# A hybrid backbone step on eight cores: attention's context and band tiles in turn, masks over partly masked blocks only, and another order of loads and matmuls in the prologue

## The chip, the cores and the metric

The kernel runs on the 8 cores of one Trainium2 chip, the same program on each, with no exchange between them. The time is in device microseconds (us) of the slowest core. Cores 0 to 3 take one latent sequence of 1024 tokens each (with a cached context of 512 keys), cores 4 to 7 take four prompts of 256 tokens each, packed as 1024 tokens. The kernel before takes 1342.61 us (median of 3 runs, 1341.64 to 1343.84).

## The reference, cut to what matters

Two layers (DEPTH = 2), model width 1024. A layer computes a modulation from a conditioning vector, an input projection, three branches (windowed attention, a bidirectional linear recurrence, a convolution module), their gated merge, an output projection with LayerNorm, and a convolutional feed-forward part with LayerNorm. What the change touches:

```
mod = silu(cond) @ w_mod + b_mod            # shift, scale, gate, twice
h   = x * (1 + scale1) + shift1
q, k, v, xb, xc = split(h @ w_in)           # q: 8 heads of 64, k and v: 2 heads
q, k = rope(q), rope(k)                     # latent tokens
s = concat([q @ k_ctx.T, where(|i - j| <= 128, q @ k_band.T, -1e30), sink])
attn = softmax(s) @ [v_ctx, v_band]         # queries in blocks of 128
```

A query block j meets the key blocks j-1, j and j+1. In block j no pair is further apart than 127 tokens, so nothing is masked there; in blocks j-1 and j+1 one triangle is masked. On cores 4 to 7 a prompt of 256 tokens is two blocks: a neighbour block is either wholly allowed or wholly masked.

## The kernel before, in words

Channels lie on partitions and tokens on the free axis. `xT` and `hT` hold x and h in eight channel chunks, and most operations work on one half `th` of 512 tokens. Five engines each run a program of their own, written out by hand (`pe_program`, `act_program`, `dve_program`, `pool_program`, `sp_program`); they meet in semaphores that count events. PSUM has eight banks of 128x512 f32; `banks.turn8` hands them out in rotation, and `pe_bank` makes TensorE wait until the last contents of a bank were read.

**Weights** go through four slots of `wsl` in the fixed order of `weight_tiles`: mod 0 to 3, win 0 to 2, mod 4 to 11, and so on. All are loaded by one queue, GpSimd's (POOL), from f32 in memory to bf16. `pool_use(name)` issues loads up to three tiles past `name`; each waits until the tile that held its slot is used up (`w_end`).

**Prologue.** SP loads x in eight blocks of 128 tokens. TensorE transposes each (two groups of four, copied out by ScalarE (ACT) and VectorE (DVE)), then computes mod 0 to 3 with 128x1 matmuls. From them VectorE makes scale and shift (`dve_mod_a`), and ScalarE makes all sixteen pieces of h (`act_first_h`, 8 chunks for each half). POOL issues mod 0 to 3, the two rope tables, the mask table (128x2816 f32 in memory), then win 0 to 2 and the recurrence's weights `lruw`. After the last piece of h SP issues the loads of the cached keys (`ck`).

**Input projection** (`pe_attn_in`). Twenty groups of eight 128x512 matmuls: for each half `th` the ten chunks kA, v, q0 to q3, xb0 to xb3. Tile win 0 holds kA, v, q0, q1; win 1 holds q2, q3; win 2 holds xb0 to xb3. ScalarE copies kA, v and xb out, VectorE applies the rotation to kA and q (`dve_rope`), reading q's banks. Transposes of k, v and the cached keys follow.

**Attention** (`pe_attn`). Eight rounds a layer: a pair of heads c (0 to 3) times a half th (0, 1). A round has nine tiles, first the four context tiles (128 keys by 512 queries), then five band tiles (one key block by 1, 2 or 3 query blocks; 11 blocks a round). For a tile TensorE computes the scores of two heads into a pair of banks (two pairs in turn); for a band tile it adds the mask by a matmul of the identity with the mask table over all the tile's columns; ScalarE takes the exponential of both heads into one of six `pt` buffers, and five tiles later (`LAG`) TensorE multiplies by the values into one of three O banks. After odd tiles a quarter of a modulation tile (8 matmuls of 128x1) is put in. At a round's end VectorE adds the sink and copies out for each head, takes one reciprocal and multiplies. In both layers the tiles stand in this order, and in both the mask is added over whole tiles.

After the last round TensorE runs the recurrence stage, whose gate matmuls need `xlb`, which VectorE casts only after its last attention work and `dve_mod_b`.

Of the kernel before, what the change touches and what calls it, by code (L numbers as in the profile page):

```python
# [9 lines left out]
AF = mybir.ActivationFunctionType  # L10
# [44 lines left out]
MASK_OFF = {}  # L55
_m = 0
for _th in range(2):
    for (_kb, _jl, _jh) in band_tiles(_th):
        MASK_OFF[(_th, _kb)] = _m
        _m += 128 * (_jh - _jl + 1)  # L60
MASK_COLS = _m
# [148 lines left out]
def build_program():  # L210
# [225 lines left out]
    h_ok = sig("h_ok")  # L436
    pre_act = sig("pre_act")
# [61 lines left out]
    for c in range(4):  # L499
        for th in range(2):  # L500
            tl = [("ctx", kc, 0, 0) for kc in range(4)] + [("band",) + bt for bt in band_tiles(th)]
# [51 lines left out]
    def pe_win(pe, l, cname, ths=(0, 1), turn=banks.turn):  # L553
# [4 lines left out]
        for th in ths:  # L558
            ps = pe_bank(pe, ("win", l, cname, th), turn())
            for kc in range(8):  # L560
                pe.wait_ge(h_ok, (l, 0, kc, th))
# [23 lines left out]
    def pe_scores(pe, l, gi):  # L585
# [11 lines left out]
        else:  # L597
# [3 lines left out]
            mo = MASK_OFF[(th, kb)]  # L601
            for e_ in range(2):
                pe.matmul(ps[:, e_, 0:n], kT[own[e_], ver[e_], kb * 128:(kb + 1) * 128], qT[own[e_], c, jl * 128:(jh + 1) * 128],
                          start=True, stop=False)
            for e_ in range(2):
                ins = pe.matmul(ps[:, e_, 0:n], identb[:], maskb[:, mo:mo + n], start=False, stop=True)
# [275 lines left out]
    def pe_program(pe):  # L882
        banks.again()
        for tb in range(8):
            for half in range(2):
                pe.wait_ge(ld["ident"], 0)
                pe.wait_ge(xin_in[tb], 0)
                ps = pe_bank(pe, ("xt", tb, half), banks.turn())
                for q in range(4):
                    c = half * 4 + q  # L890
                    ins = pe.transpose(ps[:, q * 128:(q + 1) * 128], XIN[tb][:, c * 128:(c + 1) * 128], ident[:])
                ins.then_inc(grp, ("xt", tb, half))
        for l in range(DEPTH):
            if l == 0:
                for j in range(4):
                    pe_mod(pe, 0, j)
# [79 lines left out]
    def act_first_h(act):  # L976
        act.wait_ge(mod_ok, (0, "A"))
        for th in range(2):
            act.wait_ge(by_dve, ("xt", 4 * th + 3, 1))
            act.wait_ge(by_act, ("xt", 4 * th + 3, 0))  # L980
            for c in range(8):
# [3 lines left out]
    def act_attn_in(act, l, th):  # L985
        act.wait_ge(grp, ("win", l, "kA", th))
        act.activation(kraw[:, tsl(th)], PG(("win", l, "kA", th)), AF.Copy).then_inc(by_act, ("win", l, "kA", th))
        act.wait_ge(grp, ("win", l, "v", th))
# [931 lines left out]
```

## Time and profile before

| | |
|---|---|
| median of 3 runs | 1342.61 us (1341.64 to 1343.84) |
| profiled execution, its own time | 1339.8 us |
| its span, slowest core (core 2) | 1338.2 us |
| spans of the eight cores | 1330.7 to 1338.2 us |
| TensorE busy | 1175.3 us, 88% of the span |
| VectorE busy | 815.8 us, 61% |
| ScalarE busy | 705.3 us, 53% |
| GpSimd busy | 212.3 us, 16% |
| TensorE's share of the chain that ended last | 69% |

The span runs from the first to the last instruction of the core; the execution's own time is 1.6 us longer. Busy shares are means over stages of different kinds: in the first 67 us TensorE is busy in about a quarter of the time, later mostly above 90%. Matmuls overlap, so the start of one to the start of the next is the measure of what it takes; in rows with a count the number after the start is the time that the whole row covers. Projection matmuls of 128x512 follow each other at 0.219 us.

### The profile page before, as it was taken

To read this page: it belongs to the slowest core of one execution; us is meant where nothing else is said; L and a number is where in the kernel's file an instruction comes from. 1 tells how busy PE (TensorE), PEld (TensorE's weight loads), DVE (VectorE), ACT (ScalarE), POOL (GpSimd) and SP (SyncE) were. 2 spreads that over 40 slices of the span, in tenths; PEclk is the share of its full clock that TensorE was granted. 3 is DMA by queue.
4 is the path that set the end of the run, shared out by engine and by line. 5 is a ranking of instruction groups with operands and counts; after the bars stand their busy time and mean duration, and the time that the engine had idled before them with its cause. 6 is when DMAs were issued, how large, how long until landed. Compare 5 with 4: busy or idle time off the path is not lost.

```text
span 1338.2 us, 18890 instructions; the slowest of 8 cores (1330.7 to 1338.2 us)
## 1 busy us (share of the span) xinstructions
PE 1175.3 (88%) x6469; PEld 537.9 (40%) x6578; DVE 815.8 (61%) x1145; ACT 705.3 (53%) x852; POOL 212.3 (16%) x239
## 2 busy tenths in 40 slices
PE   3298869989997899999997887998999799999994
PEld 3143334434443344444443333443444334444443
DVE  2083665766655887771279575675654688786144
ACT  2317657766236665442363775775623666553253
POOL 1231010010000133340015001010000023333000
PEclk8598989999998899999999998998999899999997
DMA  9989941551783066557058982345096315543002
GB/s 209 157 119 221 164 76 36 106 113 30 153 183 75 1 104 113 95 92 119 2 109 103 243 130 53 75 95 114 2 209 137 63 27 111 108 84 65 1 12 115
DMA packets 66892, 134.59 MB, mean 101 GB/s; under 512 B 11568, under 2 KB 46832, under 8 KB 62960
## 3 DMA queue, kind: packets, MB, share of 16 engines
q0 software_dynamic: 45328, 95.10, 44.0%
q1 hardware_dynamic: 21472, 38.28, 9.9%
q8 instruction: 55, 0.90, 0.3%
q14 instruction: 37, 0.30, 0.1%
HBM read 204.40 MB, written 14.71 MB: 164 GB/s over the span
## 4 chain that ended last, share of the span: by engine, by line
PE 69%; DVE 12%; issue 7%; DMA 6%; ACT 6%; DVEq 0%; POOL 0%; ACTq 0%; POOLq 0%
PE ps L141 69%; ACT sb_arena L147 4%; DVE sb_xT L150 4%; DMA sb_wsl<-w_mod 3%; DVE sb_arena L150 3%; DMA sb_wsl<-w_in_ext 2%; DVE sb_arena L162 1%; ACT L147 1%; DVE sb_arena L168 1%; DVE sb_xT L156 1%; DVE sb_arena L156 1%; PE ps L144 1%; DMA sb_wsl<-wts 1%; DVE sb_arena L165 1%; DVE sb_arena L153 0%
## 5 line engine op out<-in xcount | busy, mean ns | idle before, releaser
L141 PE MATMUL ps<-sb_hT,sb_wsl 128*128 128x512 bf16 x2690 | 618.4, 384 | 33.8 <-DMA sb_wsl<-w_in_ext 14.1
L141 PEld LDWEIGHTS ps<-sb_hT,sb_wsl 128*128 128x128 bf16 x2752 | 270.7, 99 | 369.0 <-issue 56.8
L156 DVE SCALAR_TENSOR_TENSOR sb_arena<-ps,sb_vecs,sb_arena 128x1020 f32<-128x1020 f32 x176 | 220.1, 1273 | 48.1 <-ACT sb_arena L147 48.1
L147 ACT ACTIVATE sb_arena<-ps,sb_vecs 128x1024 f32<-128x1024 f32 x104 | 123.5, 1189 | 156.4 <-PE ps L141 72.3
L147 ACT ACTIVATE sb_arena<-sb_xT 128x512 bf16<-128x512 f32 x128 | 73.3, 621 | 132.0 <-DVE sb_xT L156 112.9
L141 PE MATMUL ps<-sb_arena 128*128 128x512 bf16 (+6 forms) x591 | 118.9, 337 | 24.5 <-ACT sb_arena L147 15.4
L147 ACT ACTIVATE sb_arena<-ps 128x512 f32<-128x512 f32 (+4 forms) x140 | 87.9, 647 | 76.0 <-PE ps L141 67.2
L147 ACT ACTIVATE sb_arena<-ps,sb_hbm 128x512 f32<-128x512 f32 x96 | 65.6, 688 | 116.9 <-PE ps L141 112.9
L156 DVE SCALAR_TENSOR_TENSOR sb_xT<-ps,sb_der,sb_xT 128x512 f32<-128x512 f32 x64 | 47.8, 749 | 128.2 <-PE ps L141 123.1
L174 POOL DMA_DIRECT2D sb_wsl<-wts x63 | 35.1, 557 | 513.0 <-PE ps L141 513.0
L150 DVE TENSOR_TENSOR sb_xT<-sb_xT,sb_arena 128x512 f32<-128x512 f32 x160 | 103.6, 686 | 20.4 <-ACT sb_arena L147 14.1
L147 ACT ACTIVATE sb_arena<-sb_arena 128x1024 bf16<-128x1024 f32 (+2 forms) x88 | 84.4, 972 | 9.7 <-DVE sb_xT L156 4.5
L156 DVE SCALAR_TENSOR_TENSOR sb_arena<-sb_arena,ps 128x512 f32<-128x512 f32 x64 | 43.8, 685 | 68.2 <-PE ps L141 68.2
L141 PEld LDWEIGHTS ps<-sb_arena 128*128 128x128 bf16 (+1 forms) x608 | 40.4, 96 | 84.4 <-issue 77.4
L141 PE MATMUL ps<-sb_arena,sb_onesb 128*128 128x512 bf16 x157 | 48.8, 406 | 24.4 <-ACT sb_arena L147 15.2
L147 ACT ACTIVATE sb_arena<-ps,sb_ctxb 128x1024 bf16<-128x1024 f32 x64 | 66.1, 1115 | 5.3 <-PE ps L141 5.3
L141 PE MATMUL ps<-sb_arena,sb_wsl 128*128 128x512 bf16 x282 | 67.7, 379 | 0.0
L150 DVE TENSOR_TENSOR sb_arena<-sb_arena 128x1024 f32<-128x1024 f32 (+2 forms) x60 | 58.2, 978 | 14.6 <-ACT sb_arena L147 12.4
L153 DVE TENSOR_SCALAR sb_arena<-ps,sb_esink 64x512 f32<-64x512 f32 x32 | 24.0, 749 | 61.2 <-PE ps L141 60.3
L168 DVE RECIPROCAL sb_arena<-sb_arena 128x512 f32<-128x512 f32 x16 | 53.7, 3353 | 0.5
L141 PE MATMUL ps<-sb_lruT,sb_wsl 128*128 128x512 bf16 x189 | 49.5, 384 | 3.3 <-DMA sb_wsl<-wts 1.6
L141 PE MATMUL ps<-sb_confT,sb_wsl 128*128 128x512 bf16 x186 | 48.5, 384 | 4.2 <-ACT sb_confT L147 3.9
(112 smaller groups left out, 1250.2 us busy)
## 6 DMA issues: line engine op xcount, KB each, us to landing
sb_wsl<-wts POOLq DMA_DIRECT2D x30, 1024.0 KB, 9.4
sb_wsl<-w_mod POOLq DMA_DIRECT2D x24, 1024.0 KB, 17.1
sb_wsl<-wts POOLq DMA_DIRECT2D x24, 768.0 KB, 10.1
sb_upad<-sb_confT SPq DMA_DIRECT2D x128, 71.3 KB, 2.1
xk<-sb_xT SPq DMA_DIRECT2D x16, 512.0 KB, 19.2
sb_xT<-xk SPq DMA_DIRECT2D x16, 512.0 KB, 12.6
sb_arena<-wts POOLq DMA_DIRECT2D x8, 704.0 KB, 12.8
sb_wsl<-wts POOLq DMA_DIRECT2D x8, 704.0 KB, 7.8
```

The lines of the kernel that those rows point to most:

```text
L141: return Ins(self.e and self.e.matmul(out, lhsT, rhs, start=start, stop=stop))
L144: return Ins(self.e and self.e.transpose(out=out, in_=in_, identity=identity))
L147: return Ins(self.e and self.e.activation(out=out, in_=in_, func=func, **kw))
L150: return Ins(self.e and self.e.tensor_tensor(out=out, in0=in0, in1=in1, op=op))
L153: return Ins(self.e and self.e.tensor_scalar(out=out, in0=in0, scalar1=scalar1, scalar2=scalar2, op0=op0, op1=op1))
L156: return Ins(self.e and self.e.scalar_tensor_tensor(out=out, in0=in0, scalar=scalar, in1=in1, op0=op0, op1=op1))
L162: return Ins(self.e and self.e.tensor_copy(out=out, in_=in_))
L165: return Ins(self.e and self.e.stream_shuffle(out=out, in_=in_, mask=mask))
L168: return Ins(self.e and self.e.reciprocal(out=out, in_=in_))
L174: return Ins(self.e and self.e.dma_start(out=out, in_=in_))
```

## The change

Three things are done.

1. **Attention.** The tiles of a round now stand ctx 0, band 0, ctx 1, band 1, ctx 2, band 2, ctx 3, band 3, band 4. The mask matmul covers only the blocks with j != kb (`far`): one or two blocks of 128 columns, with a gap between them where there are two. The mask table shrinks from 2816 columns to 512. Both hold in both layers.
2. **Prologue, TensorE and loads.** The transposes of x and the modulation's matmuls stand in the order `FIRST`. POOL issues mod 0 to 3, the rope tables, win 0 (after mod 0 is used), win 1 (after mod 1), then the mask, `lruw`, and win 2 (after mod 2). In layer 0 the projection's groups go by weight tile: all of win 0 for both halves, then win 1, then win 2 (`BY_TILE`); layer 1 keeps the order of before (`BY_HALF`).
3. **First h.** In layer 0 ScalarE makes chunks 0 to 2 of each half, VectorE chunks 3 to 7, with a semaphore of its own (`h_dve`).

```diff
+            bt = [("band",) + b for b in band_tiles(th)]
+            tl = [t_ for kc in range(4) for t_ in (("ctx", kc, 0, 0), bt[kc])] + bt[4:]
...
+    H_ACT = 3
+    FIRST = ("x0", "m0", "x1", "x2", "x3", "x4", "x5", "x6", "m1", "x7", "m2", "m3")
+    BY_TILE = [(n, th) for j0, j1 in ((0, 4), (4, 6), (6, 10)) for th in range(2) for n in WIN_CHUNKS[j0:j1]]
+    BY_HALF = [(n, th) for th in range(2) for n in WIN_CHUNKS[:10]]
+    IN_ORDER = (BY_TILE, BY_HALF)
...
-        for th in range(2):
-            for cname in WIN_CHUNKS[:10]:
-                pe_win(pe, l, cname, (th,), banks.turn8)
+        for cname, th in IN_ORDER[l]:
+            pe_win(pe, l, cname, (th,), banks.turn8)
...
+            far = [j for j in range(jl, jh + 1) if j != kb]
+            mo = ((kb + 1) % 2) * 256 + (0 if far[0] < kb else 128)
...
             for e_ in range(2):
-                ins = pe.matmul(ps[:, e_, 0:n], identb[:], maskb[:, mo:mo + n], start=False, stop=True)
+                blocks = ps[:, e_, 0:n].rearrange("p (j t) -> p j t", t=128)[:, far[0] - jl:far[-1] - jl + 1:2, :]
+                ins = pe.matmul(blocks, identb[:], maskb[:, mo:mo + 128 * len(far)], start=False, stop=True)
...
+        dve.wait_ge(mod_ok, (0, "A"))
+        for th in range(2):
+            ...
+            for c in range(H_ACT, 8):
+                dve.tensor_scalar(hT[:, c, tsl(th)], xT[:, c, tsl(th)], der[:, c:c + 1], ALU.mult, modT[:, 0, c:c + 1],
+                                  ALU.add).then_inc(h_dve, (0, 0, c, th))
...
         pool_weights(pool, NSLOT - 1)
+        pool_use(pool, ("mod", 0, 0))
         pool.dma_start(ropec[:], ropec_d).then_inc(ld["ropec"], 0)
         pool.dma_start(ropes[:], ropes_d).then_inc(ld["ropes"], 0)
+        pool_use(pool, ("mod", 0, 1))
+        pool_use(pool, ("mod", 0, 2))
         pool.dma_start(maskb[:], maskb_d).then_inc(ld["mask"], 0)
-        for j in range(4):
-            pool_use(pool, ("mod", 0, j))
...
             pool.dma_start(lruw[:], lruw_d[l]).then_inc(ld["lruw"], l)
-            pool.wait_ge(h_ok, (l, 0, 7, 1))
+            if l == 0:
+                pool_use(pool, ("mod", 0, 3))
+                pool.wait_ge(h_dve, (0, 0, 7, 1))
+                pool.wait_ge(h_ok, (0, 0, H_ACT - 1, 1))
```

ScalarE's copies and VectorE's rotations follow the same order `IN_ORDER[l]`, and SP waits for both kinds of h in layer 0 before it issues the cached keys.

## Rows read from the trace of the kernel before

**Rows 1.** Waits of TensorE, whole span: waiter, releaser, us in total, times, longest.
```profile
PE ps L141 <- ACT sb_arena L147: 34.7, 53, 2.4
...
PE ps L141 <- DMA sb_wsl<-w_in_ext: 14.1, 2, 13.6
```

**Rows 2.** Timeline of TensorE, 0 to 75 us: start, time covered, instructions, idle before.
```profile
63.63 11.66 PE L141 MATMUL ps<-sb_hT,sb_wsl 128*128 128x512 bf16 x47 [13.65 <-DMA sb_wsl<-w_in_ext]
```

**Rows 3.** Timeline of GpSimd, 0 to 130 us: issues of the mask and of win 0, 1.
```profile
6.28 0.58 POOL L174 DMA_DIRECT2D sb_maskb<-maskb  x1
35.67 1.77 POOL L174 DMA_DIRECT2D sb_wsl<-w_in_ext  x2 [28.82 <-PE ps L141]
```

**Rows 4.** DMA issues at 5.75, 6.28, 35.67 and 62.2 us: size, us to landing.
```profile
sb_wsl<-w_in_ext POOLq DMA_DIRECT2D x1, 1024.0 KB, 27.2
...
sb_maskb<-maskb POOLq DMA_DIRECT2D x1, 704.0 KB, 50.3
...
sb_ropes<-ropes POOLq DMA_DIRECT2D x1, 256.0 KB, 45.9
...
sb_arena<-ck SPq DMA_DIRECT2D x1, 256.0 KB, 12.4
```

**Rows 5.** Timeline of ScalarE, 0 to 130 us: all of h; copy of the last group.
```profile
50.74 11.38 ACT L147 ACTIVATE sb_hT<-sb_xT,sb_modT,sb_der 128x512 bf16<-128x512 f32 x16 [16.16 <-DVE sb_der L153]
...
100.22 0.60 ACT L147 ACTIVATE sb_xbpad<-ps 128x512 bf16<-128x512 f32 x1 [1.13 <-PE ps L141]
```

**Rows 6.** Timeline of VectorE: rotations of kA, q0, q1 (layer 0); scaling of xT.
```profile
67.48 0.73 DVE L165 STREAM_SHUFFLE sb_arena<-sb_arena 128x512 f32<-128x512 f32 x1
...
72.35 0.73 DVE L165 STREAM_SHUFFLE sb_arena<-ps 128x512 f32<-128x512 f32 x1
...
75.25 0.73 DVE L165 STREAM_SHUFFLE sb_arena<-ps 128x512 f32<-128x512 f32 x1
...
731.93 6.09 DVE L153 TENSOR_SCALAR sb_xT<-sb_xT,sb_vecs 128x1024 f32<-128x1024 f32 x8
```

**Rows 7.** Waits in attention of layer 1 (TensorE 740:815; ScalarE 732:806).
```profile
PE ps L141 <- ACT sb_arena L147: 4.6, 17, 0.4
...
ACT sb_arena L147 <- PE ps L141: 19.8, 37, 1.5
```

**Rows 8.** Timeline of TensorE, part of rounds in layer 1.
```profile
749.67 0.64 PE L141 MATMUL ps<-sb_arena 128*128 128x512 bf16 x3 [0.44 <-DVE sb_arena L162]
...
765.90 0.39 PE L141 MATMUL ps<-sb_arena 64*128 64x512 bf16 x2 [0.18 <-ACT sb_arena L147]
766.22 0.35 PE L141 MATMUL ps<-sb_scond,sb_wsl 128*128 128x1 bf16 x8
766.44 0.70 PE L141 MATMUL ps<-sb_arena 128*128 128x256 bf16 x4
767.07 0.29 PE L141 MATMUL ps<-sb_maskb,sb_identb 128*128 128x128 bf16 x2
767.19 0.27 PE L141 MATMUL ps<-sb_arena 128*128 128x128 bf16 x2
```

**Rows 9.** Timeline of ScalarE: four context exponentials, a band one of 3 blocks.
```profile
753.96 4.13 ACT L147 ACTIVATE sb_arena<-ps,sb_ctxb 128x1024 bf16<-128x1024 f32 x4 [0.16 <-PE ps L141]
...
759.15 0.81 ACT L147 ACTIVATE sb_arena<-ps 128x768 bf16<-128x768 f32 x1 [0.57 <-PE ps L141]
```

**Rows 10.** Timeline of VectorE: first sum of rounds 1, 7, 8 (layer 0), 1, 7 (layer 1).
```profile
119.88 0.75 DVE L153 TENSOR_SCALAR sb_arena<-ps,sb_esink 64x512 f32<-64x512 f32 x1 [18.21 <-PE ps L141]
...
180.14 0.75 DVE L153 TENSOR_SCALAR sb_arena<-ps,sb_esink 64x512 f32<-64x512 f32 x1 [2.25 <-PE ps L141]
...
187.53 0.75 DVE L153 TENSOR_SCALAR sb_arena<-ps,sb_esink 64x512 f32<-64x512 f32 x1 [0.18 <-DVE sb_attnT L150]
...
748.05 0.75 DVE L153 TENSOR_SCALAR sb_arena<-ps,sb_esink 64x512 f32<-64x512 f32 x1 [10.03 <-PE ps L141]
...
806.45 0.75 DVE L153 TENSOR_SCALAR sb_arena<-ps,sb_esink 64x512 f32<-64x512 f32 x1 [2.25 <-PE ps L141]
```

**Rows 11.** Timeline of TensorE in layer 0: attention's first scores; first gates after it.
```profile
103.90 0.61 PE L141 MATMUL ps<-sb_arena 64*128 64x512 bf16 x4 [1.16 <-ACT sb_arena L147]
...
196.86 1.86 PE L141 MATMUL ps<-sb_arena,sb_lruw 128*128 128x512 bf16 x4 [8.36 <-DVE sb_arena L162]
```

More of the change, by code:

```diff
@@ L52, in band_tiles @@
     return out
[L55 to L61, printed above, removed]
+MASK_COLS = 512
 def weight_tiles():
@@ L560, in pe_win @@
             for kc in range(8):
-                pe.wait_ge(h_ok, (l, 0, kc, th))
+                pe.wait_ge(h_dve if l == 0 and kc >= H_ACT else h_ok, (l, 0, kc, th))
                 ins = pe.matmul(ps, wv[:, kc, off:off + 128], hT[:, kc, tsl(th)], start=(kc == 0), stop=(kc == 7))
@@ L883, in pe_program @@
         banks.again()
-        for tb in range(8):
+        for what in FIRST:
+            j = int(what[1])
+            if what[0] == "m":
+                pe_mod(pe, 0, j)
+                continue
             for half in range(2):
                 pe.wait_ge(ld["ident"], 0)
-                pe.wait_ge(xin_in[tb], 0)
-                ps = pe_bank(pe, ("xt", tb, half), banks.turn())
+                pe.wait_ge(xin_in[j], 0)
+                ps = pe_bank(pe, ("xt", j, half), banks.turn())
                 for q in range(4):
                     c = half * 4 + q
-                    ins = pe.transpose(ps[:, q * 128:(q + 1) * 128], XIN[tb][:, c * 128:(c + 1) * 128], ident[:])
-                ins.then_inc(grp, ("xt", tb, half))
+                    ins = pe.transpose(ps[:, q * 128:(q + 1) * 128], XIN[j][:, c * 128:(c + 1) * 128], ident[:])
+                ins.then_inc(grp, ("xt", j, half))
         for l in range(DEPTH):
-            if l == 0:
-                for j in range(4):
-                    pe_mod(pe, 0, j)
             pe_attn_in(pe, l)
@@ L1269, in dve_attn @@
         dve.wait_ge(ld["ropes"], 0)
-        for th in range(2):
-            for name in ("kA", "q0", "q1", "q2", "q3"):
+        for name, th in IN_ORDER[l]:
+            if name[0] in "kq":
                 dve_rope(dve, l, name, th)
@@ L1646, in sp_program @@
         for l in range(DEPTH):
-            sp.wait_ge(h_ok, (l, 0, 7, 1))
+            if l == 0:
+                sp.wait_ge(h_dve, (0, 0, 7, 1))
+                sp.wait_ge(h_ok, (0, 0, H_ACT - 1, 1))
+            else:
+                sp.wait_ge(h_ok, (l, 0, 7, 1))
             sp.dma_start(ckf, ck_d[l].rearrange("(k p) n -> p k n", p=128)).then_inc(ck_in, l)
@@ L1739, in _mask_table @@
 def _mask_table(sample):
-    m = np.zeros((128, MASK_COLS), np.float32)
+    m = np.zeros((128, 4, 128), np.float32)
     k = np.arange(128)[:, None]
-    for th in range(2):
-        for (kb, jl, jh) in band_tiles(th):
-            off = MASK_OFF[(th, kb)]
-            for j in range(jl, jh + 1):
-                q = np.arange(128)[None, :]
-                if sample:
-                    ok = np.abs((kb * 128 + k) - (j * 128 + q)) <= 128
-                else:
-                    ok = np.broadcast_to(np.array(kb // 2 == j // 2), (128, 128))
-                m[:, off + (j - jl) * 128: off + (j - jl + 1) * 128] = np.where(ok, 0.0, NEGM)
-    return m
+    q = np.arange(128)[None, :]
+    for odd in range(2):
+        if sample:
+            after, before = k <= q, k >= q
+        else:
+            after, before = np.full((128, 128), odd == 0), np.full((128, 128), odd == 1)
+        m[:, 2 * odd] = np.where(after, 0.0, NEGM)
+        m[:, 2 * odd + 1] = np.where(before, 0.0, NEGM)
+    return m.reshape(128, MASK_COLS)
 def _weight_tile(mats, w_in_ext, name):
```

36 lines of the change are left out of this document (19 added, 17 removed).

## The prediction

> **What bounds the kernel now.** I read the waits of TensorE first. Outside the prologue TensorE is almost always the engine that works, so what it waits for is what can be won: 34.7 us in all for ScalarE, and 14.1 us for win tiles of which 13.6 are one wait [rows 1]. The timeline of TensorE puts that one wait at the end of the prologue: it has finished the modulation and stands idle for 13.65 us until 63.63 us, when win 0 is there [rows 2]. h is not what it waits for: the sixteen pieces take 11.38 us from 50.74, so half 0 is complete at 56.4 and half 1 at 62.1, and half 1 isn't read before the eleventh group [rows 5].
>
> Why win 0 comes so late stands in the issues. It is issued at 35.67 and lands 27.2 us later, at 62.9 [rows 3, 4]. POOL's queue lands in order: the second rope table at 5.75 + 45.9 = 51.65, the mask at 6.28 + 50.3 = 56.58, win 0 next. So the mask occupies the queue for 4.93 us right ahead of win 0, and the moment of win 0's issue does not matter.
>
> Attention is the other stage. In layer 0 the first scores are at 103.90, the values of round 7 are complete at 180.14 [rows 11, 10]. A round takes (180.14 - 119.88) / 6 = 10.04 us in layer 0 (one round there runs partly at the lower clock) and (806.45 - 748.05) / 6 = 9.73 in layer 1 [rows 10]. Neither TensorE nor ScalarE is full: TensorE waits 4.6 us for ScalarE, ScalarE 19.8 us for TensorE [rows 7]. After round 7 VectorE sets the pace: round 8's sums begin 0.18 us after round 7's product, at 187.53, so a round costs VectorE 7.39 us, and TensorE stands 8.36 us until the gates at 196.86 [rows 10, 11]. What is saved before round 7's values are complete reaches the gates in full; what is saved in the last stretch behind it doesn't count.
>
> **The change part by part.**
>
> *Mask load.* The table falls to 512 of 2816 columns and goes behind win 0 and win 1. Win 0 then follows the rope tables directly: -4.93 us [rows 3, 4]. The 0.9 us that is left of it (4.93 x 512 / 2816) lies behind win 1 and its first reader is attention, 40 us later. Bounds: 0 if the queue is held by something else, 5.8 if the last part of the mask also slowed win 0.
>
> *Split h.* ScalarE's piece is 11.38 / 16 = 0.71 us; VectorE's I bound from the scaling of xT, 6.09 / 8 = 0.76 us for 1024 columns of f32, so 0.38 to 0.76 for 512 [rows 5, 6]. I take 0.45: half 0 is ready after max(3 x 0.71, 5 x 0.45) = 2.3 us, at 53.0, half 1 at 55.3. Without the split half 0 would be ready at 56.4, still ahead of win 0 at 58.7. So it is worth nothing by itself. It is costed at nothing on VectorE too, which was idle until the first kA. What it does move is SP's load of the cached keys, which waited for the last h: from 62.2 to 55.4 or so, into the time of win 0. That load takes 12.4 us beside POOL's queue [rows 4]. I take 0.5 us for what it costs win 0 (bounds 0 and 1.7, half of the 3.3 us in which both run).
> The Trainium skill says, in "DMA: Bandwidth & Descriptors", section "Queues, rings and completion order", that a DMA engine takes turns between its queues, packet by packet. By that rule win 0 would lose about the upper bound; no row of before has both at this point, and the sum keeps 0.5.
>
> *Issue order.* Win 0's issue moves from 35.67 to about 22, win 1's from 36.6 to 36; both stay behind mod 3 and the rope tables in the same queue, so nothing is gained. Win 2 goes behind the mask's rest and lruw. Before, it was there when the seventh group needed it, some 12 us after win 0; now its first reader is the thirteenth group, 21 us after. Covered. Transposes and mod 0 in turn: x 7 is not needed before h, 16 us later. Nothing.
>
> *Groups by tile.* Twenty groups as before; 63.63 to 100.22 is 36.6 us for them, 1.73 each once the clock is up [rows 2, 5]. What changes is VectorE's order: rotations stand at 72.35 - 67.48 = 4.87 us for kA, 2.90 for a q [rows 6]. Ten of them are 2 x 4.87 + 8 x 2.90 = 32.9 us without the pauses that the order of before had in the middle. TensorE reuses q's banks eight groups later: group 20 needs the bank of the last q (q3, half 1), of which VectorE is done reading 1.5 us into its rotation. With kA's start at 62.5: 62.5 + 32.9 - 2.9 + 1.5 = 94.0, and group 20 would start at 63.63 - 4.4 + 34.9 - 1.3 = 92.9. A wait of about 1.1, of which I take 0.9; bounds 0 and 2.5.
>
> Prologue: -4.9 + 0.5 + 0.9 = -3.5 us.
>
> *Masks.* Four of eleven blocks a round fall away, for two heads. Two 128-column mask matmuls go by in 0.12 us (767.07 to 767.19) [rows 8], 0.06 a block and head: 8 x 0.055 = 0.44 us a round at the upper clock (128 / 512 of 0.219 us).
> The Trainium skill says in "SBUF — State Buffer", section "Door 1: The DMA port swizzle", that any non-contiguous PSUM access significantly slows matmuls. The blocks here are runs of 128 with one gap, and only in tiles of three blocks; no row of before has such an output.
>
> *Order of tiles.* By ScalarE a context tile is 4.13 / 4 = 1.03 us, a band tile of three blocks 0.75 to 0.81, of two 0.55, of one 0.35 (0.2 less a block of 2 x 128) [rows 9]; 7.3 us a round. By TensorE, from the rows of one stretch [rows 8]: context scores 0.44 (2 x 0.219), values of a context tile 0.44, a block of scores, mask or values 0.11 for two heads, a quarter of mod 0.22 to 0.25. That is 8.1 us a round before, 7.7 after. I went through a round slot by slot with three rules: TensorE runs scores, mod, values in order; scores of tile i need the exponential of i-2 (and 0.15 us); an exponential starts after the one before and 0.3 us behind its scores (an estimate that makes the rows' round come out). VectorE's release of the O bank costs TensorE 0.44 us at the sixth slot (before 749.67) [rows 8], 0.6 with a shorter mask ahead of it.
> Before: the scores of context tiles 1 to 4 start at 0, 0.8, 1.9, 2.95, since ScalarE is the slower (1.03 to 0.9); band tiles then at 4.0, 5.0, 6.8, 7.9, 9.0, where TensorE is; the next round at 9.70. The row says 9.73.
> After: 0, 0.9, 1.9, 2.8, 3.9, 4.6, 6.4, 7.1, 8.35, the next round at 8.90; for half 1 the same sum. ScalarE's and TensorE's stretches of slowness no longer stand one behind the other. So 0.8 us a round, 0.44 from the masks and 0.36 from the order. Bounds: 0.44 - 0.44 = 0 (the order costs what the masks give) and 1.4 (TensorE packed, 7.7 + 0.6 = 8.3).
>
> Per layer: six rounds between the first and the seventh, 6 x 0.8 = 4.8. In the first round TensorE runs its band slots at the lower clock, where the masks cost twice (0.9), and 0.4 from an exponential of a band tile between those of context; the start of the eighth gives 0.4 before round 7 is complete. Together 6.5. A round of 8.9 still leaves VectorE's 7.39 hidden, and behind round 7 its two rounds and the cast stay as they are. The values of band tiles are wanted three slots earlier; POOL's copies of v end some 2 us after the first scores, the slot is 5 us after. Two layers: -13.0.
>
> Sum: -3.5 - 13.0 = -16.5 us. On the profiled span 1338.2 - 16.5 = 1321.7, own time 1323.3; on the median, which is 2.8 above that execution, 1342.6 - 16.5 = 1326.
>
> **The rivals.**
>
> *A, only masks.* The order gains nothing since two score pairs make TensorE wait as often (17 waits for ScalarE in this stretch already come with it [rows 7]). 0.44 a round: 2 x (6 x 0.44 + 1.3) = 7.9, with the prologue 11: 1331.
>
> *B, packed.* ScalarE's 19.8 us of waiting [rows 7] show that it has room, and all waits for it go: rounds of 8.3. 2 x (6 x 1.4 + 2.2) = 21, with 4.9 in the prologue 26: 1317. Against it: the O bank's wait stays, and two buffers leave little slack behind a 1.03 us exponential.
>
> *C, gapped masks slow.* Two mask matmuls a tile of three blocks, twice a round, cost double: 4 x 0.11 = 0.44 back. 2 x 6 x 0.36 + 2.2 + 3.5 = 10: 1333. This is the rule named above; the rows speak neither way, since runs of 128 columns are long.
>
> *D, prologue moves nothing.* The DMA engines, not the queue's order, set win 0, or the q banks hold the groups. 13.0 is left: 1329.5.
>
> *E, slower.* In turn, each context score waits for the exponential of the context tile two before, with a band tile's exponential of 0.35 to 0.8 us in between, too short to cover wait, score and latency (0.15 + 0.44 + 0.3 = 0.9). If TensorE also comes late from the values, ScalarE idles 0.44 us at each of four context tiles: 9.7 - 0.44 + 4 x 0.44 = 11.0 a round, 1.3 x 14 = 18 us more, less 3.5: 1357. It decides from a round of 9.7 + 3.5 / 14 = 9.95 on. For it: the waits for ScalarE of 0.18 us before a context score [rows 8]. Against it: with four context tiles in a row that same chain is 1.03 long and was covered.
>
> **How the numbers follow.** Forecast 0.58 (its own range 1320 to 1331), A 0.13, B 0.11, C 0.05, D 0.05, E 0.08. The range for 8 in 10 takes in the forecast, A, C, D and half of B: 1316 to 1334. About 0.2% (2.7 us) is what this measurement can tell from nothing. Faster: all but E, 0.92; of E 0.03 lies within 2.7 us, 0.05 above.
>
> **What would show it.** First projection matmul of layer 0 at 59.2 (right) or after 61 (D); the cached keys' load issued near 55. Last copy of xb3 near 96.7. Rounds of 8.9 in layer 1 between VectorE's first sums; 9.3 is A or C (C if a 256-column mask pair takes over 0.3 us from start to start), 8.3 B, over 9.9 E. Round 7's sums at 170 in layer 0 instead of 180.1. VectorE's 0.18 us between rounds 7 and 8 stays; if it is gone the gain behind round 7 counted and the time is lower. Wrong would be: a wait of TensorE for w_mod within attention, for vaug at the seventh slot, or for q's banks above 2.5 us.

## The result, and the profile after

| | before | after |
|---|---|---|
| median of the runs taken side by side | 1343.22 us (1341.64 to 1443.07, 4 runs) | 1324.88 us (1323.85 to 1326.07, 4 runs) |
| ratio | | 0.9872, interval 0.9861 to 0.9884 |
| profiled execution: own time, span of the slowest core | 1339.8, 1338.2 us (core 2) | 1325.0, 1323.3 us (core 4) |
| mean span of the 8 cores | 1335.4 us | 1320.8 us |

The changed kernel is 1.3% faster; forecast were 1326.0 us and a range of 1316 to 1334. A second set of runs of the same kernel gave the ratio 0.9877 (0.9815 to 0.9940). In some executions one die ran at a lower granted clock, as in that of 1443.07, without which the median before is 1342.61; the ratios leave these out.

When a core's projection starts varies by 4 us with the arrival of win 0, so I compare stages by the mean of the eight cores (differences are taken before rounding). The points are TensorE's first projection matmul, its first scores of a layer, VectorE's first sum of round 7, and TensorE's first gates:

```
stretch (us)                                  before    after   difference   forecast
start to first projection matmul                62.6     58.7      -3.9        -4.4
to attention's first scores, layer 0            41.0     40.6      -0.4        +0.9
to round 7's sums, layer 0                      74.5     67.6      -6.9        -6.5
to the gates                                    16.7     18.4      +1.6         0
to first scores, layer 1                       534.8    535.5      +0.7         0
to round 7's sums, layer 1                      74.4     67.6      -6.8        -6.5
to the gates                                    16.7     18.2      +1.6         0
to the end                                     514.6    514.2      -0.4         0
```

The two savings that the forecast counted came: win 0 earlier and the rounds shorter. Its cost at the groups (+0.9) did not, and that nothing changes behind round 7 was wrong. TensorE's timeline at the prologue's end (start, time covered, instructions, idle before), which answers to [rows 2]:

```profile
59.25 37.15 PE L135 MATMUL ps<-sb_hT,sb_wsl 128*128 128x512 bf16 x156 [9.65 <-DMA sb_wsl<-w_in_ext]
...
100.18 0.52 PE L135 MATMUL ps<-sb_arena 64*128 64x512 bf16 x4 [1.16 <-ACT sb_arena L141]
```

The wait for win 0 falls from 13.65 to 9.65 us, and on this core the twenty groups then run as one piece: neither win 1, win 2 nor a bank of q stops them. (156 of the 160 matmuls have a record.) On cores 1 and 7 the last group waits 0.15 and 0.35 us for a bank that VectorE still reads. GpSimd's timeline shows the new order of issues, with the mask behind win 1, and SyncE's queue the cached keys 7 us sooner than before:

```profile
22.66 0.90 POOL L168 DMA_DIRECT2D sb_wsl<-w_in_ext  x1 [16.32 <-PE ps L135]
...
36.30 0.88 POOL L168 DMA_DIRECT2D sb_wsl<-w_in_ext  x1 [12.74 <-PE ps L135]
37.17 0.56 POOL L168 DMA_DIRECT2D sb_maskb<-maskb  x1
...
55.13 1.95 SPq L168 DMA_DIRECT2D sb_arena<-ck  x3
```

h in its two shares, first ScalarE's, then VectorE's, against [rows 5]:

```profile
50.37 4.34 ACT L141 ACTIVATE sb_hT<-sb_xT,sb_modT,sb_der 128x512 bf16<-128x512 f32 x6 [12.97 <-DVE sb_der L147]
...
50.34 4.65 DVE L147 TENSOR_SCALAR sb_hT<-sb_xT,sb_der,sb_modT 128x512 bf16<-128x512 f32 x10 [0.18 <-DVE sb_der L147]
```

All of h is there at 55.0, 7 us sooner than before; a piece costs VectorE 0.47 us (estimated 0.45).

The waits of attention in layer 1, from round 1's sums to round 7's (738.08 to 791.02, core 4), waiter, releaser, us in total, times, longest; [rows 7] are before's in a wider stretch:

```profile
PE ps L135 <- DVE sb_arena L156: 5.2, 6, 0.9
...
ACT sb_arena L141 <- PE ps L135: 8.9, 22, 0.8
```

TensorE no longer waits for ScalarE at all; over the same six rounds before, that was 4.0 us in 15 waits. What it waits for now is VectorE's O bank, once a round, and that wait has grown from 2.8 to 5.2 us. ScalarE's waiting for TensorE fell from 15.0 to 8.9.

The totals of this one wait can only be compared between cores of the same kind. On core 2 before and core 4 after, the value matmul just ahead of the wait has no record, and its time, 0.25 us a round, is counted as waiting. Cores that have the record show 1.3 to 1.4 us before and 3.8 after, at the same length of round. The two value matmuls of 128x512 around the wait, on core 3 before, then on core 3 after:

```profile
755.26 0.38 PE L141 MATMUL ps<-sb_arena 128*128 128x512 bf16 x1
755.89 0.64 PE L141 MATMUL ps<-sb_arena 128*128 128x512 bf16 x3 [0.25 <-DVE sb_arena L162]
...
751.25 0.38 PE L135 MATMUL ps<-sb_arena 128*128 128x512 bf16 x1
752.28 1.18 PE L135 MATMUL ps<-sb_arena 128*128 128x512 bf16 x7 [0.66 <-DVE sb_arena L156]
```

Behind round 7, VectorE and GpSimd in layer 0 (VectorE's first sum of round 7, its product, the first sum of round 8; then GpSimd's two tables of taps):

```profile
167.35 0.75 DVE L147 TENSOR_SCALAR sb_arena<-ps,sb_esink 64x512 f32<-64x512 f32 x1 [1.49 <-PE ps L135]
...
173.88 2.33 DVE L144 TENSOR_TENSOR sb_attnT<-sb_arena 128x512 bf16<-128x512 f32 x1 [0.17 <-DVE sb_arena L162]
...
176.38 0.75 DVE L147 TENSOR_SCALAR sb_arena<-ps,sb_esink 64x512 f32<-64x512 f32 x1 [0.18 <-DVE sb_attnT L144]
...
173.75 1.91 POOL L144 TENSOR_TENSOR sb_arena<-sb_stk,sb_vecs 128x1024 bf16<-128x1024 f32 x1 [1.64 <-PE ps L135]
175.62 2.35 POOL L144 TENSOR_TENSOR sb_confT<-sb_stk,sb_vecs 128x1024 bf16<-128x1024 f32 x1
```

From round 7's sums to round 8's there are now 9.03 us instead of 7.39 [rows 10]. The wait ahead of round 8 is 0.18 as before; the missing 1.64 us lies in the product itself, an instruction that took 0.69 in every other round. 0.13 us ahead of it GpSimd had begun a table of taps. In the kernel before this table began at 186.98 in layer 0, 0.31 us after round 7's product had begun:

```profile
186.67 0.69 DVE L150 TENSOR_TENSOR sb_attnT<-sb_arena 128x512 bf16<-128x512 f32 x1 [0.17 <-DVE sb_arena L168]
...
186.98 2.15 POOL L150 TENSOR_TENSOR sb_arena<-sb_stk,sb_vecs 128x1024 bf16<-128x1024 f32 x1 [1.39 <-PE ps L141]
```

### The profile page after: what moved, and what is told of

The parts are those of the page before. It is cut to its first block, busy times and chain, and to the rows that moved or that the text cites. A ratio compares the mean times of both kernels' runs of the same rounds, so it can differ in the third digit from the quotient of the medians.

```text
span 1323.3 us, 18896 instructions; the slowest of 8 cores (1317.1 to 1323.3 us)
## 1 busy us (share of the span) xinstructions
PE 1166.5 (88%) x6469; PEld 534.9 (40%) x6578; DVE 823.7 (62%) x1155; ACT 699.0 (53%) x842; POOL 210.6 (16%) x239
## 4 chain that ended last, share of the span: by engine, by line
PE 72%; DVE 11%; issue 6%; DMA 5%; ACT 5%; DVEq 0%; ACTq 0%; POOLq 0%
PE ps L135 71%; DVE sb_xT L144 4%; ACT sb_arena L141 3%; DMA sb_wsl<-w_in_ext 3%; DVE sb_arena L144 2%; DMA sb_wsl<-w_mod 1%; ACT L141 1%; DVE sb_arena L156 1%; DVE sb_arena L162 1%; DVE sb_xT L150 1%; DMA sb_wsl<-wts 1%; DVE sb_arena L150 1%; PE ps L138 1%; DVE sb_arena L159 1%; DVE sb_arena L147 0%
## 5 line engine op out<-in xcount | busy, mean ns | idle before, releaser
L135 PE MATMUL ps<-sb_arena 128*128 128x512 bf16 (+7 forms) x591 | 115.6, 339 | 17.9 <-DVE sb_arena L156 12.2
L141 ACT ACTIVATE sb_arena<-ps,sb_ctxb 128x1024 bf16<-128x1024 f32 x64 | 71.3, 1114 | 23.4 <-PE ps L135 22.9
L135 PEld LDWEIGHTS ps<-sb_arena 128*128 128x128 bf16 (+1 forms) x608 | 37.7, 95 | 80.8 <-issue 74.1
L144 DVE TENSOR_TENSOR sb_arena<-sb_arena 128x1024 f32<-128x1024 f32 (+2 forms) x60 | 58.0, 975 | 14.6 <-ACT sb_arena L141 12.4
```

Source lines behind the costliest of these rows:

```text
L135: return Ins(self.e and self.e.matmul(out, lhsT, rhs, start=start, stop=stop))
L141: return Ins(self.e and self.e.activation(out=out, in_=in_, func=func, **kw))
L144: return Ins(self.e and self.e.tensor_tensor(out=out, in0=in0, in1=in1, op=op))
```

## The experiments

Of the kernels that have no ratio below, only stages are read.

**The three parts alone.**

prologue_only is the changed kernel with attention's old order of tiles and the old masks (the table of 2816 columns, loaded at the new, late place):

```diff
-            bt = [("band",) + b for b in band_tiles(th)]
-            tl = [t_ for kc in range(4) for t_ in (("ctx", kc, 0, 0), bt[kc])] + bt[4:]
+            tl = [("ctx", kc, 0, 0) for kc in range(4)] + [("band",) + bt for bt in band_tiles(th)]
...
-                ins = pe.matmul(blocks, identb[:], maskb[:, mo:mo + 128 * len(far)], start=False, stop=True)
+                ins = pe.matmul(ps[:, e_, 0:n], identb[:], maskb[:, mo:mo + n], start=False, stop=True)
```

> The kernel after with attention as before: context tiles first, masks over whole tiles, the mask table of full width (2816 columns), loaded at the late place behind win 1. Theory (the mask's load ahead of win 0 is the prologue's whole gain): first projection matmul near 59 us as in the kernel after (63.6 before), rounds of 9.73 as before, 3.5 to 4.5 us faster than before, ratio 0.997. Rival (it is the bytes of the mask that count, wherever they stand in the queue, since the DMA engines are full until 86 us): win 2, lruw or the cached keys come too late instead, first scores near 103 to 104, time as before within 1 us. Rival (the prologue gives more than the forecast because the attention stage starts with less DMA traffic behind it): over 6 us.

Measured: 1337.61 us in the profiled execution; mean span 1331.2, that is 4.2 below before. First projection matmul at 57.6 to 59.8 (mean 58.8), 40.5 more to the first scores, rounds of 9.73 to 9.74 (9.98 in layer 0 of two cores), gates 16.7 after round 7's sums. So the prologue gives its 4.2 us with attention as it was, and leaves attention alone.

order_only is the kernel before with the two lines of the new tile order:

```diff
-            tl = [("ctx", kc, 0, 0) for kc in range(4)] + [("band",) + bt for bt in band_tiles(th)]
+            bt = [("band",) + b for b in band_tiles(th)]
+            tl = [t_ for kc in range(4) for t_ in (("ctx", kc, 0, 0), bt[kc])] + bt[4:]
```

> The kernel before with only the order of attention's tiles changed (context and band in turn), masks over whole tiles, prologue as before. Theory of the forecast: 0.36 us a round, rounds of 9.35 to 9.4, TensorE's waits for ScalarE inside rounds gone, 2 x (6 x 0.36 + 0.4) = 5 us faster, ratio 0.996. Rival A (the order gains nothing, masks are all): rounds of 9.7, ratio 1.000. Rival (the order takes away ScalarE's part but VectorE's bank release then costs more): rounds of 9.3 with a wait for VectorE near 0.8 us a round in place of 0.44.

Measured: 1331.24 us, ratio 0.9921 (0.9891 to 0.9951), mean span 1325.5; rounds 9.07 in layer 0 and 9.01 in layer 1. TensorE's waits in the six rounds of layer 1 (core 2, which has the record of the matmul ahead of the wait), and the two matmuls around one of them:

```profile
PE ps L141 <- DVE sb_arena L162: 3.1, 6, 0.5
...
755.35 0.38 PE L141 MATMUL ps<-sb_arena 128*128 128x512 bf16 x1
756.27 1.19 PE L141 MATMUL ps<-sb_arena 128*128 128x512 bf16 x7 [0.55 <-DVE sb_arena L162]
```

The order alone takes away every wait for ScalarE and 0.72 us a round (9.73 to 9.01), twice what I gave it. In layer 0 the gates follow after 16.7 us, in layer 1 after 18.4.

masks_only is the kernel before with the 512-column table and mask matmuls over far blocks alone:

```diff
-                ins = pe.matmul(ps[:, e_, 0:n], identb[:], maskb[:, mo:mo + n], start=False, stop=True)
+                blocks = ps[:, e_, 0:n].rearrange("p (j t) -> p j t", t=128)[:, far[0] - jl:far[-1] - jl + 1:2, :]
+                ins = pe.matmul(blocks, identb[:], maskb[:, mo:mo + 128 * len(far)], start=False, stop=True)
```

> The kernel before with only the masks changed: over blocks with j != kb, table of 512 columns, loaded at its old place ahead of win 0; tiles in the old order, prologue otherwise as before. Theory: load -4.0 us (first projection matmul near 59.5), rounds 0.44 shorter only if TensorE's time sets them in the band tiles: 9.3; with the first rounds 2 x (6 x 0.44 + 1.3) = 8, together 12 us, ratio 0.991. Rival (in the old order the time taken from band tiles is taken back by the wait for the O bank behind them): rounds of 9.5 or more, together 7 us or less, ratio 0.995. Rival C (a gap in the PSUM output slows the mask matmul): a pair of 256-column mask matmuls takes over 0.30 us from its start to the next instruction's, where a pair without a gap took 0.23.

Measured: 1342.65 us, ratio 0.9994 (0.9975 to 1.0013), mean span 1334.1. Rounds in layer 1 are 9.41 to 9.42 on six cores; in layer 0 they are 9.71 to 10.19, partly at a lower granted clock (on core 6 it is 0.89 from 115 to 145 us). Six rounds of layer 1 (core 2):

```profile
PE ps L135 <- ACT sb_arena L141: 4.3, 15, 0.4
PE ps L135 <- DVE sb_arena L156: 1.7, 6, 0.3
```

The masks save TensorE 0.44 us of work a round (estimated from eight blocks of 128 columns), but ScalarE still stops it 15 times for 4.3 us; 0.32 is left (9.73 to 9.41). Even that doesn't reach the total: round 7's product meets the table of taps in layer 0, on core 2

```profile
178.85 2.45 DVE L144 TENSOR_TENSOR sb_attnT<-sb_arena 128x512 bf16<-128x512 f32 x1 [0.17 <-DVE sb_arena L162]
```

and the stretch to the gates is 18.4 to 18.5 us instead of 16.7, nearly everywhere in both layers. Six rounds gain 1.9 us in layer 1, and the collision takes 1.7 of them.

masks_only shows one thing more. Its loads stand in the order of before, with only the mask table smaller, and win 0 is issued as late as before (36.89 us on core 2). Its first projection matmul stands at 58.5 to 60.0 us all the same (mean 59.1, before 62.6), and half by half it needs 40.8 us from there to the first scores, as before (41.0) and in the changed kernel (40.6). On three cores it waits 0.2, 0.2 and 1.3 us for win 2, on five not at all. TensorE on core 2:

```profile
58.48 36.99 PE L135 MATMUL ps<-sb_hT,sb_wsl 128*128 128x512 bf16 x160 [9.39 <-ACT sb_hT L141]
```

So the 3.5 us at win 0 need neither the new order of issues nor the split of h nor the groups by tile. (The view names ScalarE as the last releaser; its first eight pieces of h were done by 55.6.) The mean span is only 1.3 us below before all the same: the two collisions take 3.3, layer 0's way to round 7's sums 0.6, and from the gates to layer 1's first scores 1.9 us more go by, whose cause is open.

**The collision.** order_only shows it best, since one of its two layers has it and the other not. On core 3, VectorE's product of round 7 and GpSimd's two tables, in layer 0:

```profile
180.22 0.69 DVE L150 TENSOR_TENSOR sb_attnT<-sb_arena 128x512 bf16<-128x512 f32 x1 [0.17 <-DVE sb_arena L168]
...
180.26 2.42 POOL L150 TENSOR_TENSOR sb_arena<-sb_stk,sb_vecs 128x1024 bf16<-128x1024 f32 x1 [1.71 <-PE ps L141]
182.65 1.90 POOL L150 TENSOR_TENSOR sb_confT<-sb_stk,sb_vecs 128x1024 bf16<-128x1024 f32 x1
```

and in layer 1:

```profile
801.47 2.43 DVE L150 TENSOR_TENSOR sb_attnT<-sb_arena 128x512 bf16<-128x512 f32 x1 [0.17 <-DVE sb_arena L168]
...
801.45 1.91 POOL L150 TENSOR_TENSOR sb_arena<-sb_stk,sb_vecs 128x1024 bf16<-128x1024 f32 x1 [2.03 <-PE ps L141]
803.32 2.35 POOL L150 TENSOR_TENSOR sb_confT<-sb_stk,sb_vecs 128x1024 bf16<-128x1024 f32 x1
```

In layer 0 the product begins 0.04 us ahead of the table: it takes 0.69 and the table 0.5 longer. In layer 1 the table begins 0.02 us ahead: it takes its 1.91, and the product 1.74 longer. The gates follow after 16.73 and after 18.4 us. The other seven cores show the same within 0.02 us.

late_taps makes GpSimd wait with its tables until the casts that the gates need are done:

```diff
             pool.wait_ge(ld["stk"], 0)
+            pool.wait_ge(xlb_ok, (l, 0))
```

> The kernel after, with one wait added: GpSimd makes the first two tap tables w4 (two broadcast multiplications of 128x1024, some 2 us each) only after VectorE's cast xlb, not right after attention's last values. Theory (the 1.64 us by which round 7's product on VectorE is longer in the kernel after, 2.33 against 0.69, is GpSimd's multiplication running beside it): the product is 0.69 again in both layers, from round 7's first sum to the gates 16.7 us instead of 18.3, 3.2 us faster than the kernel after, near 0.985 of before. Rival (the long product has another cause, for instance DMA writes into the same memory, the fa and win 3 tiles landing then): still 2.3, and no change of the time. Rival (the collision moves to where VectorE starts again after the cast, and costs there what it saved): product 0.69, but the time as the kernel after within 1 us.

Measured: the product of round 7 takes 0.69 again and the gates follow after 16.73 and 16.66 us, on all cores. Six of the eight cores end at 1315.7 to 1321.0; no total is read from this run. On core 3:

```profile
173.16 0.69 DVE L144 TENSOR_TENSOR sb_attnT<-sb_arena 128x512 bf16<-128x512 f32 x1 [0.17 <-DVE sb_arena L162]
...
183.37 1.91 POOL L144 TENSOR_TENSOR sb_arena<-sb_stk,sb_vecs 128x1024 bf16<-128x1024 f32 x1 [11.99 <-DVE sb_arena L156]
```

late_taps_again is the same kernel, for a total.

> The kernel of late_taps once more, for a total: in its first runs two cores ran at a lower clock (0.93) and no ratio could be read. Theory (in the changed kernel GpSimd's tap tables cost VectorE 1.6 us per layer, all of it on the chain to the gates): 1324.9 - 3.3 = 1321.6, ratio to the kernel before 0.984. Rival (the tables, moved behind the gates' inputs, delay what they feed by as much as they give): 1324.9, ratio 0.9865.

Measured: ratio 0.9848 (0.9803 to 0.9893), mean span 1318.0, 2.8 below the changed kernel; gates after 16.73 and 16.66 us on all cores. TensorE's wait ahead of the gates in layer 0 is 8.80 us here and 10.44 in the changed kernel:

```profile
184.95 2.72 PE L135 MATMUL ps<-sb_arena,sb_lruw 128*128 128x512 bf16 x6 [8.80 <-DVE sb_arena L156]
```

```profile
185.71 2.72 PE L135 MATMUL ps<-sb_arena,sb_lruw 128*128 128x512 bf16 x6 [10.44 <-DVE sb_arena L156]
```

The cause of the 1.64 us is shown: nothing but the tables' start is different, and the stretch is whole again in both layers. How much of the 3.2 us (1.6 in each layer) reaches the kernel's time is less sure: the mean over cores says 2.8, the interval of the ratio holds both 0.984 and 0.987.

**The prologue's parts.** no_split gives all of h to ScalarE (`H_ACT = 8`, and no wait on `h_dve`):

```diff
-    H_ACT = 3
+    H_ACT = 8
...
-                pe.wait_ge(h_dve if l == 0 and kc >= H_ACT else h_ok, (l, 0, kc, th))
+                pe.wait_ge(h_ok, (l, 0, kc, th))
```

> The kernel after with all sixteen pieces of the first h on ScalarE as before. Theory (the split is worth nothing, since win 0 lands last): half 0 complete near 56.3, first projection matmul at 57 to 60 us as in the kernel after, cached keys issued at 62 instead of 55; first scores within 0.5 us of the kernel after's at equal arrival of win 0 (41 us behind the first projection matmul). Rival (with h at 56.4 and win 0 as early as 56.4 to 57.5 on some cores, h becomes the last on these): first matmul never before 56.5, and the second half's groups wait near 62. Rival (the cached keys' load steals from win 0 in the kernel after): first matmul 1 us or more earlier than there.

Measured: first projection matmul at 57.8 to 61.0 (mean 59.1; the changed kernel 58.7), 40.5 to 41.2 more to the first scores. On cores 0 and 1 the last group waits 0.8 us for a bank that VectorE still reads. The split is worth nothing that a core's scatter of 4 us would let me see. Nor does a cost of the cached keys' early load show: without it win 0 is not sooner.

by_half takes the groups of layer 0 half by half again, as the kernel before:

```diff
-    IN_ORDER = (BY_TILE, BY_HALF)
+    IN_ORDER = (BY_HALF, BY_HALF)
```

> The kernel after with layer 0's projection groups in the order of before (half 0, then half 1). Theory of the forecast's step: the groups by tile let win 2 come late at no cost; here the seventh group needs win 2 at 12 us after the first (near 71 us), where it lands near 73 to 76, so TensorE waits 2 to 5 us. The rotations do not hold TensorE in either order. From the first projection matmul to the first scores: 41.0 us in the kernel after, 43 to 46 here. Rival (win 2 is early enough now, since the mask is smaller): no wait, 40 to 41 us. Rival (the order by tile costs the 0.9 us for q's banks that was forecast): this one is 0.9 us shorter between those points.

Measured: win 0 as early as in the changed kernel (57.5 to 59.7), but 47.1 to 50.2 us from there to the first scores, at 105.5 to 108.5: later than before's 102.2 to 105.0. TensorE's timeline on core 0:

```profile
58.08 12.80 PE L135 MATMUL ps<-sb_hT,sb_wsl 128*128 128x512 bf16 x47 [8.96 <-DMA sb_wsl<-w_in_ext]
75.17 1.01 PE L135 MATMUL ps<-sb_hT,sb_wsl 128*128 128x512 bf16 x2 [4.28 <-DMA sb_wsl<-w_in_ext]
```

The groups that read win 2 stand still for 4.28 us, and in the 9.8 us behind the stop the granted clock is 0.74, a mean between its levels of 1.2 and 2.4 GHz, where the changed kernel, as far into its groups, has 1.00 (2.4 GHz). Busy time of the engines, granted clock, DMA share and GB/s in the two stretches, by_half first:

```profile
75.17:85.00 9.83, 9.61 (x34) 3.90 (x36) 2.66 (x6) 2.01 (x4) 0.00 (x0) 0.74 0.70 95
```

```profile
76.30:86.00 9.70, 9.65 (x46) 4.41 (x45) 8.80 (x17) 0.60 (x1) 1.76 (x2) 1.00 1.16 153
```

4.28 and 0.26 x 9.83 = 2.6 are together 6.9, close to the 6.7 us by which core 0 takes longer from its first projection matmul to its first scores (47.66) than core 4 of the changed kernel (40.93).

The groups' order is not the only thing that decides here, as masks_only has the same order of groups. There win 2 is issued at 43.36 us ahead of `lruw` and lands 26.1 us later, at 69.5 (core 2); in by_half it is issued at 42.51 us behind the mask and `lruw` in the same queue and lands 32.5 us later, at 75.0 (core 0). So half by half is harmless with win 2 at its old place and costs 7 us with it at the new one. How much of the 5.5 us comes from `lruw` ahead and how much from the cached keys' load, which in by_half runs beside it, no run separates.

big_load is the changed kernel with as many bytes ahead of win 0 as the old mask had (it loads 576 KB more than it needs into a place that nothing reads before it is overwritten):

```diff
+        pool.dma_start(attnT[:, :, :].rearrange("p c t -> p (c t)")[:, 0:2304], wmod_d[1, 0:128, 0:2304]).then_inc(extra_in, 0)
```

> The kernel after with one more load that nothing needs: 128 x 2304 of f32 from the modulation weights into the attention's output tile (dead then), issued right behind the rope tables, so as many bytes as the mask was shortened by, at its old place. Theory (the queue lands in order and the mask's bytes ahead of win 0 are the prologue's gain): first projection matmul 4.0 us later than in the kernel after (57 to 60 there, 61 to 64 here), the rest the same. Rival (most of the gain in the prologue comes from win 0's issue at 22 us instead of 35.7 or from the load spread over time): first matmul less than 2 us later.

Measured: first projection matmul at 62.1 to 64.8 (mean 63.1), 4.4 later than in the changed kernel and where it was before. On core 5:

```profile
63.08 36.24 PE L135 MATMUL ps<-sb_hT,sb_wsl 128*128 128x512 bf16 x160 [14.23 <-DMA sb_wsl<-w_in_ext]
```

So it is the bytes ahead of win 0 in its queue that set its arrival, and within the scatter all of the gain at win 0 is theirs, as masks_only says from the other side.

**A faster version.** Behind round 7 the gates wait for casts that stand behind VectorE's last two rounds (16.7 us, TensorE idle for half of it). early_gates has ScalarE cast the first gates' input from the bank, lets them use free banks first, and moves the tables of taps out of the way (the rest of the edit gives the first steps of the recurrence another buffer and puts the second half of the modulation ahead of the last round):

```diff
+        if c == 0:
+            act.activation(two(xlb), PG2(("lc", l, c)), AF.Identity, bias=V(l, "lcb", c, 1)).then_inc(xlb0_ok, (l, 0))
...
-        pe.wait_ge(xlb_ok, (l, c))
+        pe.wait_ge(xlb_ok if c else xlb0_ok, (l, c))
...
+            if c == 0:
+                pe_gates(pe, l, c, GATES[0:1])
+                banks.i = 0
+                pe_gates(pe, l, c, GATES[1:3])
...
         if c == 0:
-            pool.wait_ge(pv_done, (l, NT - 1, 1))
+            pool.wait_ge(ix_ok, (l, 0, 1))
```

> The kernel after, with the start of the recurrence stage taken out from behind VectorE's last attention work: ScalarE casts the first xlb straight from PSUM, the first two early gates go into a buffer that VectorE no longer reads, dve_mod_b stands ahead of round 8's sums, the tap tables are made at other times (the second in attention's first round, the first after the recurrence's inputs), and the stage's first bank pairs are 0, 1, 0, 1 in both layers. Theory (TensorE's 8 to 10 us ahead of the first gates are pure waiting for VectorE's two rounds and the cast): gates 7 to 8 us earlier after round 7's values than in the kernel after (10 to 11 us behind round 7's first sum, not 18.3), VectorE goes on without its 4.8 us wait for ScalarE, 5 to 7 us a layer in all, 10 to 14 us faster than the kernel after, near 0.978 of before. Rival (the recurrence stage is held by VectorE's chain, so early gates only make TensorE wait later): gates early, but the time only 3.2 us (the tap tables' part) to 5 us less. Rival (nothing is won, TensorE waits at the first product with attention's output instead, since that needs round 8): under 3 us.

Measured: 1316.67 us (1315.2 to 1318.12), ratio 0.9759 (0.9657 to 0.9861), mean span 1309.0. All its four runs lie below every run of the changed kernel (1323.57 at least), so it is faster than both kernels. The gates come 9.3 us after round 7's sums in both layers instead of 18.3. From the gates to the next layer's scores 3.3 us are given back, and 3.7 to the end. In the recurrence behind them stand new waits of TensorE for ScalarE; that these are what takes the 3.3 and 3.7 back was not tested. For 780 to 880 us, core 6:

```profile
PE ps L135 <- ACT sb_arena L141: 5.7, 4, 2.1
```

The changed kernel has one such wait there, of 2.1 us. Some 18 us were won at the gates (2 x 9.0) and 11.8 were kept in the mean of the cores (7.6 in the slowest, 1323.3 to 1315.7).

after_again is the changed kernel once more beside early_gates.

> The kernel after, unchanged, on the same chip as the run beside it, for comparison: rounds of 8.83 to 8.85, 18.3 us from round 7's first sum to the gates in both layers, ratio to before 0.986 to 0.988.

Measured: ratio 0.9877 (0.9815 to 0.9940), gates 18.36 and 18.23 us after round 7's sums on the mean of the cores: the collision is there in both profiled executions of the changed kernel.

## Why the prediction was right, and where not

**Mask load.** Right, and slightly too large. The mean of the first projection matmul moved by 3.9 us for a forecast of 4.4 (4.93 less 0.5); big_load gives 4.4 for 576 of the 704 KB, masks_only 3.5 for as many. In core 4 it stands at 59.25, where the text had 59.2. Against a mean of eight cores one core's row was a sharp number for something that varies by 4 us.

**Split h, and the cached keys' load.** The split is worth nothing, as said. The 0.5 us for the cached keys' load was not found: no_split, with a later load, has win 0 no sooner. I had weighed with it the rule of the Trainium skill ("DMA: Bandwidth & Descriptors", "Queues, rings and completion order") that a DMA engine takes turns between its queues packet by packet. The two loads lay beside each other and the keys' took 14.3 us instead of 12.4, but no run here shows win 0 delayed by the 1.7 us that the rule made possible; the scatter would hide a part of it, so the runs decide nothing on the rule.

**Groups by tile.** The wait for q's banks (+0.9) was mis-sized: it comes at the group that I named, the twentieth, but on two of the eight cores only and with 0.15 and 0.35 us; the stretch became 0.4 us shorter instead. The load of win 2 was rightly called covered, and the forecast did give the reason, its first reader being the thirteenth group. What it did not say is what hangs on that: in this kernel, with the mask and `lruw` ahead of win 2, the groups half by half cost 7 us (by_half). The regrouping makes good what the new order of loads takes; the smaller mask table does not need it, since masks_only has its 3.5 us in the old order.

**Masks and order.** The sum was nearly right: 0.90 us a round for 0.80 (9.73 to 8.83), 6.9 and 6.8 us up to round 7's values for 6.5. The split of it was upside down, and this is a step that failed: the order of tiles was sized at half of what it gives. I had 0.44 for the masks and 0.36 for the order; the order alone gives 0.72, the masks alone 0.32, and on top of the order 0.18 (9.01 to 8.83). The waits that stand in the views explain it in part. The new order takes away all of TensorE's waiting for ScalarE, 0.67 us a round (4.0 in 6), and lengthens the wait for the O bank from 0.22 to 0.52 us a round (1.3 and 3.1 in 6); the remaining 0.35 of its 0.72 stands in no wait of the views, and where it lies is open. The slot-by-slot working had put the O bank's wait at 0.44 before and 0.6 after, and [rows 8] misled it: that 0.44 holds a matmul without a record. On cores with all records it is 0.2 to 0.25 before (core 3 above) and 0.63 after (3.8 in 6).

The masks then come on top. Their 0.44 us of work less leaves TensorE earlier at a bank that VectorE releases at its own time: from the value matmul ahead of the wait to the one behind it are 0.92 us in order_only (755.35 to 756.27) and 1.03 in the changed kernel (751.25 to 752.28). So 0.11 came back at this wait, 0.15 in pauses that I can't place, and 0.18 stayed. Rival A (the order gains nothing) and rival E (it costs) fall by order_only; rival B's 8.3 would need that wait gone.

What I put into the first round (0.9 + 0.4 + 0.4 = 1.7) was too much: up to the first sums it is 0.8 us in layer 0 and 1.0 in layer 1. The six rounds gave 6.2 and 5.8 for 4.8, so that two errors covered each other.

**Gapped masks.** Rival C is out. One mask pair over two blocks with a gap, and the instruction behind it, in the changed kernel:

```profile
738.22 0.39 PE L135 MATMUL ps<-sb_maskb,sb_identb 128*128 128x256 bf16 x2
738.45 0.34 PE L135 MATMUL ps<-sb_scond,sb_wsl 128*128 128x1 bf16 x8
```

0.23 us from start to start, which is also what a pair of 256 columns without a gap took before (748.66 to 748.89). The Trainium skill says in "SBUF — State Buffer", "Door 1: The DMA port swizzle", that non-contiguous PSUM access slows matmuls significantly; for runs of 128 columns the trace disagrees, and the measurement decides.

**Behind round 7.** "Behind round 7 its two rounds and the cast stay as they are" is the step that failed outright, a term put at nothing: +1.6 us in each layer, 3.2 beside the 16.5 that were forecast. I had followed the chain on VectorE and asked only whether TensorE's slower rounds would show; what GpSimd does at that moment I did not look at, although its row stood at 186.98, 0.31 us behind the product's start. The tables are released by attention's last values on TensorE, the product by VectorE's own chain, so a change of the rounds moves one against the other.

**The sum.** 16.5 us were forecast, 14.6 came in the mean of the cores (14.9 in the slowest, 1338.2 to 1323.3); the medians differ by 17.7 (1342.61 to 1324.88). Against the forecast the table has +0.5 at win 0, -1.3 at the groups, -0.8 in attention, +3.2 at the gates and +0.3 in the rest: 1.9 less gained than forecast, after errors of both signs. 1326.0 lies within 1.2 us of the median because before's profiled execution (1339.8), on which the sum was put, lay 2.8 us under the median of its runs and after's (1325.0) at its own. That closeness is luck, since the error of the sum is larger than it.

## What to carry to other kernels

When a stage gets shorter, the instructions that two engines start for different reasons shift against each other: list what GpSimd starts around each VectorE instruction with two inputs from SBUF on the chain, since a tenth of a microsecond decides which of them pays. When several savings meet at one release, take them away one by one in the forecast, as the saved time may only lengthen the wait there. And where a load is called covered, name the order of work that covers it and what stands ahead of it in its queue: here half by half did no harm with win 2 ahead of `lruw` and cost 7 us with it behind.

## What the runs showed of the hardware

A product of two SBUF operands on VectorE (128x512) took 0.69 us, and 2.26 to 2.45 when a GpSimd product that reads SBUF had begun 0.01 to 0.2 us before it; when it began 0.04 us ahead instead, the GpSimd instruction took 2.42 instead of 1.91. VectorE's sums beside the same tables, which read PSUM, kept their 0.75. The Trainium skill has this in "SBUF — State Buffer", "Who interferes with whom": two SBUF inputs on VectorE contend with a GpSimd instruction that reads SBUF, and the order of issue decides who blocks. The trace agrees in both directions, with 1.74 us for the product that came second and 0.5 for the table that did.

A stop of 4.28 us on TensorE (by_half, core 0) was followed by a granted clock of 0.74 in the next 9.8 us: the stop cost 60% more than its own length. I had not counted on the clock in any wait of the prologue.
